# Recurrent block and first part of the attention rewritten in order and buffers, with all value tiles kept in the first part

## What was changed

- Recurrent block. The padded copy of x goes away: ScalarE makes the first tap from PSUM, and VectorE makes the other three taps straight from PSUM, with three small instructions at the seam of the two halves. The x tile so holds its PSUM pair until its convolution is done. The gates move to pairs 2 and 3, and the order of a step becomes x(n), gates(n-1), y(n), then all o tiles of that step. ScalarE does the first tap ahead of tanh; VectorE does convolution of block n and the first gate product of block n-1 by turns, then the o residuals and scans. `l_xc` has four buffers. Only two of the four first norms stand ahead of the block; the other two come after its first x and y tiles.
- Attention part one. The compression weights W1, the masks and tables, `keep`, `addc` and the zeroing of QA are issued ahead of the norm or early in part one; wtok, W2 and the position rows later. The queries of steps 0 and 1 are now tiles at the end of part one, each emptied half by ScalarE and half by VectorE. SBUF buffers are laid out anew for it.
- Attention part two. In the first four steps (qt = 0) ScalarE, not VectorE, empties the fill tiles selt and ot. All sixteen value tiles are in part one, as they were.

```diff
 def lru_order():
 
     order = []
@@ -341,18 +347,24 @@
         order.append((what, a, b, pair))
     o = 0
     for n in range(LN + 1):
-        if n >= 1:
+        if n == 0:
             for u in range(2):
-                tile("r", n - 1, u, 0)
-                tile("i", n - 1, u, 1)
-                if 6 <= n <= 8:
-                    for _ in range(3 if n < 8 else 2):
-                        tile("o", 0, o, o % 2)
-                        o += 1
+                tile("x", 0, u, u)
+                tile("y", 0, u, 2 + u)
+            continue
         if n < LN:
-            for i, what in enumerate(("x", "y")):
-                for u in range(2):
-                    tile(what, n, u, 2 * i + u)
+            for u in range(2):
+                tile("x", n, u, u)
+        for u in range(2):
+            tile("r", n - 1, u, 2)
+            tile("i", n - 1, u, 3)
+        if n < LN:
+            for u in range(2):
+                tile("y", n, u, 2 + u)
+        if 6 <= n <= 8:
+            for _ in range(6 if n < 8 else 4):
+                tile("o", 0, o, o % 2)
+                o += 1
...
+def lru_conv(s, n, u):
+
+    return 9 * (s * LN + n) + (3 if u == 0 else 9)
+
+
 def lru_taken(K, s, tile):
 
     what, a, b = tile[:3]
     U = s * 2 * LN + 2 * a + b
     if what == "x":
-        return K.l_tap, U + 1
+        return K.l_conv, lru_conv(s, a, 1) - (1 if b == 0 else 0)
...
+                act.wait_ge(K.l_tile, lru_done(s, "x", n, u))
+                if n >= 2:
+                    act.wait_ge(K.l_ix, U - 3)
+                e.activation(out=K.l_xc[(2 * n + u) % 4][:], in_=K.pair[u], func=AF.Identity, scale=K.lvec[:, n, 3:4], bias=K.lvec[:, n, 4:5]).then_inc(K.l_tap, 1)
...
-                e.activation(out=K.l_xpad[u][:, 3:3 + HT], in_=ps, func=AF.Identity).then_inc(K.l_evac, 1)
...
-    def conv(n):
-        for u in range(2):
-            U = s * 2 * LN + 2 * n + u
+    def conv(n, u):
+
+        ps, xc = K.pair[u], K.l_xc[(2 * n + u) % 4]
+        at = lru_conv(s, n, u) - (3 if u == 0 else 6)
+        dve.wait_ge(K.l_tap, s * 2 * LN + 2 * n + u + 1)
+        for back in (1, 2, 3):
+            w = K.lvec[:, n, 3 - back:4 - back]
             if u == 1:
-
-                dve.wait_ge(K.l_evac, U)
-                if n >= 1:
-                    dve.wait_ge(K.l_conv, 3 * (U - 2) + 3)
-                e.tensor_copy(out=K.l_xpad[1][:, 0:3], in_=K.l_xpad[0][:, HT:HT + 3]).then_inc(K.l_halo, 1)
-                dve.wait_ge(K.l_halo, s * LN + n + 1)
+                dve.wait_ge(K.l_conv, at)
+                e.scalar_tensor_tensor(out=xc[:, 0:back], in0=K.pair[0][:, HT - back:HT], scalar=w, in1=xc[:, 0:back], op0=ALU.mult, op1=ALU.add).then_inc(K.l_conv, 1)
+                at += 1
             else:
-                dve.wait_ge(K.l_padz, s + 1)
-            dve.wait_ge(K.l_evac, U + 1)
-            dve.wait_ge(K.l_tap, U + 1)
-            for j, k in enumerate((2, 1, 0)):
-                dve.wait_ge(K.l_conv, 3 * U + j)
-                e.scalar_tensor_tensor(out=K.l_xc[u][:], in0=K.l_xpad[u][:, k:k + HT], scalar=K.lvec[:, n, k:k + 1],
-                                       in1=K.l_xc[u][:], op0=ALU.mult, op1=ALU.add).then_inc(K.l_conv, 1)
+                dve.wait_ge(K.l_conv, at)
+            e.scalar_tensor_tensor(out=xc[:, back:HT], in0=ps[:, 0:HT - back], scalar=w, in1=xc[:, back:HT], op0=ALU.mult, op1=ALU.add).then_inc(K.l_conv, 1)
+            at += 1
+
+    def intake(m, u):
+
+        U = s * 2 * LN + 2 * m + u
+        dve.wait_ge(K.l_tanh, 2 * U + 2)
+        dve.wait_ge(K.l_conv, lru_conv(s, m, u))
+        e.scalar_tensor_tensor(out=K.l_ig[u][:], in0=K.l_ig[u][:], scalar=1.0, in1=K.l_xc[(2 * m + u) % 4][:], op0=ALU.add, op1=ALU.mult).then_inc(K.l_ix, 1)
...
+        for u in range(2):
+            if n == 0 and u == 1:
+                norm_vector(K, dve, s, 0, 2)
+                norm_vector(K, dve, s, 0, 3)
+            if n < LN:
+                conv(n, u)
+            if n >= 1:
+                intake(n - 1, u)
...
+    [("gt", h, 0) for h in range(2)] + [("q", k, j) for k in range(2) for j in range(2)]
...
-WCH_HERE = [0, 1, 12, 13, 2, 3, 14, 15]
+WCH_HERE = [0, 1, 12, 13, 2, 3, 14, 15, 4, 5, 6, 7]
...
+        elif kind == "q":
+            ps = bank(tile)
+            u = 8 + 2 * a + b
+            pe.wait_ge(*wch_landed(K, s, u))
+            for kc in range(KC):
+                mm = e.matmul(ps[:], lhsT=K.wch[u % 3][:, kc, :], rhs=K.xn[:, kc, tsl(0)], start=(kc == 0), stop=(kc == KC - 1))
+            mm.then_inc(K.n_p, 1)
...
 def nsa1_gpsimd(K, pool, s):
     e = pool.e
+
     pool.wait_ge(K.f_tile, ffn_done(2 * s, "b", FJ - 1, 1))
-    for u in range(8):
-        if u >= 3:
-            was = WCH_HERE[u - 3]
-            pool.wait_ge(K.n_p, P_N * s + P_AT[("kv", was, 3) if was < 4 else ("kk", was - 12, 3)] + 1)
+    for u in range(3):
+        e.dma_start(out=K.wch[u][:], in_=K.nsa_wch[WCH_HERE[u]]).then_inc(K.d_wch[u], 16)
+    pool.wait_ge(K.f_act_done, 48 * (2 * s + 1))
+    for kvi in range(2):
+        e.dma_start(out=K.W1[:, kvi], in_=K.nsa_w1[kvi]).then_inc(K.d_nw1, 16)
+    e.dma_start(out=K.keep[:], in_=K.c_keep).then_inc(K.d_nkeep, 16)
+    e.dma_start(out=K.addc[:], in_=K.c_addc).then_inc(K.d_nkeep, 16)
+    e.dma_start(out=K.ident[:], in_=K.c_ident).then_inc(K.d_ntab, 16)
+    e.dma_start(out=K.negI[:], in_=K.c_negI).then_inc(K.d_ntab, 16)
+    e.dma_start(out=K.maskD[:], in_=K.c_maskD).then_inc(K.d_ntab, 16)
+    e.dma_start(out=K.maskE[:], in_=K.c_maskE).then_inc(K.d_ntab, 16)
+    e.memset(K.QA[64:96], 0.0).then_inc(K.n_pzero, 1)
+    pool.wait_ge(K.xn_done, after_norm(K, s, 2))
+    e.dma_start(out=K.posP[:], in_=K.nsa_posP).then_inc(K.d_nw1, 16)
+    for u in range(3, 12):
+        pool.wait_ge(K.n_p, P_N * s + P_AT[last_of_chunk(u - 3)] + 1)
         e.dma_start(out=K.wch[u % 3][:], in_=K.nsa_wch[WCH_HERE[u]]).then_inc(K.d_wch[u % 3], 16)
-        if u == 2:
-            pool.wait_ge(K.xn_done, after_norm(K, s, 2))
-            for kvi in range(2):
-                e.dma_start(out=K.W1[:, kvi], in_=K.nsa_w1[kvi]).then_inc(K.d_nw1, 16)
-            e.dma_start(out=K.posP[:], in_=K.nsa_posP).then_inc(K.d_nw1, 16)
+        if u == 5:
             e.dma_start(out=K.wtok[:], in_=K.nsa_wtok).then_inc(K.d_wtok, 16)
             e.dma_start(out=K.W2k[:], in_=K.nsa_w2k).then_inc(K.d_nw2, 16)
             e.dma_start(out=K.W2v[:], in_=K.nsa_w2v).then_inc(K.d_nw2, 16)
             for g in range(4):
-                e.dma_start(out=K.KA[64:128, 0, g, :], in_=K.c_krow).then_inc(K.d_krow, 16)
                 e.dma_start(out=K.KA[64:73, 1, g, :], in_=K.c_krow[0:9]).then_inc(K.d_krow, 16)
                 e.dma_start(out=K.KCT[64:73, g, :], in_=K.c_kcrow).then_inc(K.d_krow, 16)
+        if u == 7:
+            for g in range(4):
+                e.dma_start(out=K.KA[64:128, 0, g, :], in_=K.c_krow).then_inc(K.d_krow, 16)
+            pool.wait_ge(K.n_pzero, s + 1)
+            query_rows(K, pool, s, 0)
+            query_rows(K, pool, s, 1)
+        if u == 9:
+
+            pool.wait_ge(K.n_p, P_N * s + P_AT["hid", 1, 1] + 1)
+            e.dma_start(out=K.maskC[:], in_=K.c_maskC).then_inc(K.d_ntab, 16)
...
+            todo += [Fill("q", k + 2, j, qt == 0) for j in range(2)]
+        outs = [Fill("w", qt - 1, 4 * g + m, False) for m in range(4)] if qt > 0 and g < 2 else []
+        turns = [Fill("ot", k - 1, kk, qt == 0) for kk in range(2)] if k > 0 else []
         todo += turns + outs if g == 0 else outs + turns
         if k + 1 < len(STEPS):
-            todo.append(new("selt", k + 1))
-        todo.sort(key=lambda f: f.kind == "selt")
-        for i, f in enumerate(sorted(f.i for f in todo)):
-            todo[i].i = f
+            todo.append(Fill("selt", k + 1, 0, qt == 0))
...
+            elif f.kind == "selt":
+                e.activation(out=K.QA[96:128, f.a % 3, :, :], in_=K.psum[7][96:128].unsqueeze(1).to_broadcast([32, 4, TT]), func=AF.Identity).then_inc(K.fill_act, 1)
+            elif f.kind == "ot":
+                e.activation(out=K.oTq[:, 2 * (f.a % 4) + f.b, :], in_=K.psum[7], func=AF.Identity).then_inc(K.fill_act, 1)
...
-    p_emptied(K, pool, s, P_TILES[-1])
-    e.dma_start(out=K.ident[:], in_=K.c_ident).then_inc(K.d_ntab, 16)
-    e.dma_start(out=K.negI[:], in_=K.c_negI).then_inc(K.d_ntab, 16)
-    e.dma_start(out=K.maskD[:], in_=K.c_maskD).then_inc(K.d_ntab, 16)
-    e.dma_start(out=K.maskE[:], in_=K.c_maskE).then_inc(K.d_ntab, 16)
-    e.dma_start(out=K.maskC[:], in_=K.c_maskC).then_inc(K.d_ntab, 16)
-    e.dma_start(out=K.keep[:], in_=K.c_keep).then_inc(K.d_nkeep, 16)
-    e.dma_start(out=K.addc[:], in_=K.c_addc).then_inc(K.d_nkeep, 16)
-    e.memset(K.QA[64:96], 0.0).then_inc(K.n_pzero, 1)
-    pool.wait_ge(K.n_pzero, s + 1)
-
-    def qrow(k):
-        qt, g = STEPS[k]
-        if k >= 3:
-            pool.wait_ge(K.c_score, s * N_CH + LAST_OF[k - 3] + 1)
```

(125 more changed lines are left out.)

70 lines of the change are left out of this document (32 added, 38 removed).

## What the kernel has to compute

```python
def rglru_mixer(x, w_in, conv_w, conv_b, gate_w, gate_b, a_param, w_out):
    y_br, x_br = jnp.split(x @ w_in, 2, axis=-1)            # width 1280 each
    y_br = jax.nn.gelu(y_br)
    xc = causal_dwconv(x_br, conv_w, conv_b)                # 4 taps along time
    xb = xc.reshape(B, S, LRU_BLOCKS, LRU_BLOCK_W)          # 10 blocks of 128
    g = jnp.einsum('bsnc,gncd->gbsnd', xb, gate_w).reshape(2, B, S, LRU_WIDTH)
    r_gate, i_gate = jax.nn.sigmoid(g + gate_b[:, None, None, :])
    log_a = -LRU_C * r_gate * jax.nn.softplus(-a_param)
    a = jnp.exp(log_a)
    bterm = jnp.sqrt(-jnp.expm1(2.0 * log_a)) * i_gate * xc
    h = linear_scan(a, bterm)                               # h[t] = a[t] h[t-1] + bterm[t]
    return (h * y_br) @ w_out

# h = x (2048 tokens, width 1024)
# layer 0: h += rglru_mixer(rmsnorm(h)); h += conv_ffn(rmsnorm(h))
# layer 1: h += nsa_mixer(rmsnorm(h));   h += conv_ffn(rmsnorm(h));  out = rmsnorm(h)
# nsa_mixer: projections to q, three pairs of k and v, and gates; the first pair goes
# through a small MLP over blocks of 32 tokens ("compress"); then attention over the
# compressed blocks, over the 8 best blocks of 64, and over a window of 512;
# the three outputs are gated, summed and projected.
# conv_ffn: width 3072, gated, with a causal 3-tap convolution.
```

## Where the time went without the edit

| | |
|---|---|
| time, median of 3 runs | 4774.77 us (4773.79 to 4775.64) |
| profiled execution, its own time | 4777.99 us |
| its span in the trace, slowest of 8 cores | 4776.9 us (fastest 4755.8) |
| busy: TensorE, VectorE, ScalarE | 3967.4, 2632.7, 2247.5 us |
| mean granted TensorE clock | 0.928 |
| granted clock, feed-forward, 500 to 900 us | 1.00 |
| granted clock, recurrent block, 100 to 450 us in pieces of 50 | 0.74, 0.84, 0.77, 0.83, 0.90, 0.77, 0.79 |
| starts of the first convolution tap in the chain of waits, steps without o tiles | 96.64, 126.50, 156.36, 186.60, 216.46 us |
| the same, across the three steps with o tiles | 216.46, 263.12, 308.33, 346.13 us |

### One profiled run, no edit

How to read it: one execution, slowest core, us unless ns; L and a number is a source line. 1 busy time by engine, 2 the same in 40 slices (tenths; PEclk the granted TensorE clock), 3 DMA queues, 4 the chain that set the end, 5 groups by cost and what they waited for, 6 DMA issues and landing times.

```text
span 4776.9 us, 68906 instructions; the slowest of 8 cores (4755.8 to 4776.9 us)
## 1 busy us (share of the span) xinstructions
PE 3967.4 (83%) x25268; PEld 1938.0 (41%) x25268; DVE 2632.7 (55%) x4026; ACT 2247.5 (47%) x2318; POOL 265.4 (6%) x484
## 2 busy tenths in 40 slices
PE   4676999977788897999855769999777888879997
PEld 1232444423555563444312224444335555534443
DVE  4656555642755534565656665556437554345656
ACT  5755423232667793322356543332335677843232
POOL 0000000011000000000000000000110000000000
PEclk9787999988999998999977889999889999989998
DMA  4110322131212102212341102221322121022121
GB/s 98 24 22 9 49 41 40 29 48 29 32 25 31 24 13 44 47 31 43 76 100 22 22 9 49 43 37 29 50 31 32 25 29 27 10 49 45 27 49 71
DMA packets 82456, 180.55 MB, mean 38 GB/s; under 512 B 11656, under 2 KB 16008, under 8 KB 81360
## 3 DMA queue, kind: packets, MB, share of 16 engines
q0 software_dynamic: 64480, 142.38, 19.0%
q1 hardware_dynamic: 17648, 33.75, 2.4%
HBM read 301.67 MB, written 16.78 MB: 67 GB/s over the span
## 4 chain that ended last, share of the span: by engine, by line
PE 65%; DVE 17%; issue 8%; ACT 7%; DMA 3%; DVEq 1%; POOL 0%; ACTq 0%; SPq 0%; POOLq 0%
PE pp L660 26%; PE pp L670 13%; PE pp L1214 4%; PE pp L1235 3%; PE pp L428 3%; DVE xn L286 3%; PE pp L1255 2%; DVE l_xc L510 2%; PE pp L1212 2%; PE pp L844 2%; DVE l_r L536 2%; PE pp L1253 1%; PE pp L866 1%; DMA n_wch<-nsa_wch 1%; PE pp L269 1%
## 5 line engine op out<-in xcount | busy, mean ns | idle before, releaser
L660 PE MATMUL pp<-xn,f_win 128*128 128x512 bf16 x6144 | 1330.0, 379 | 0.2 <-DMA f_win<-ffn_win 0.2
L1282 ACT ACTIVATE n_pT<-pp 128x1024 bf16<-128x1024 f32 x888 | 871.1, 1024 | 341.6 <-PE pp L1214 97.5
L660 PEld LDWEIGHTS pp<-xn,f_win 128*128 128x128 bf16 x6144 | 601.4, 98 | 727.0 <-issue 3.4
L734 DVE SCALAR_TENSOR_TENSOR f_ac<-f_apad,fvec,f_ac 128x1024 f32<-128x1024 f32 x384 | 493.1, 1284 | 643.6 <-ACT f_ac L692 622.5
L689 ACT ACTIVATE f_apad<-pp 128x1024 f32<-128x1024 f32 x192 | 197.0, 1026 | 1157.7 <-PE pp L660 1157.7
L670 PE MATMUL pp<-f_act,f_wo 128*128 128x512 bf16 x3072 | 684.5, 384 | 53.9 <-DVE hT L722 30.6
L722 DVE TENSOR_TENSOR hT<-hT,pp 128x1024 f32<-128x1024 f32 x384 | 465.6, 1220 | 163.9 <-PE pp L670 163.3
L670 PEld LDWEIGHTS pp<-f_act,f_wo 128*128 128x128 bf16 x3072 | 300.9, 99 | 429.9 <-issue 79.1
L1214 PE MATMUL pp<-n_QA,n_KA 128*128 128x512 bf16 (+3 forms) x1280 | 356.4, 351 | 25.9 <-ACT n_pT L1282 10.7
L1235 PE MATMUL pp<-n_Vaug,n_pT 128*128 128x65 bf16 x6592 | 343.9, 195 | 25.0 <-DVE n_otmp L1367 15.5
L1235 PEld LDWEIGHTS pp<-n_Vaug,n_pT 128*128 128x128 bf16 x6592 | 300.2, 99 | 149.2 <-issue 42.6
(11 more groups left out here) (163 smaller groups left out, 3961.9 us busy)
## 6 DMA issues: line engine op xcount, KB each, us to landing
f_win<-ffn_win POOLq DMA_DIRECT2D x96, 512.0 KB, 5.2
n_wch<-nsa_wch POOLq DMA_DIRECT2D x144, 256.0 KB, 3.8
f_wo<-ffn_wout POOLq DMA_DIRECT2D x96, 256.0 KB, 6.0
hT<-xT SPq DMA_DIRECT2D x8, 2048.0 KB, 30.0
outT<-xn SPq DMA_DIRECT2D x8, 2048.0 KB, 9.8
l_win<-lru_win POOLq DMA_DIRECT2D x20, 512.0 KB, 5.9
l_wo<-lru_wout POOLq DMA_DIRECT2D x20, 256.0 KB, 6.4
n_W<-nsa_w POOLq DMA_DIRECT2D x4, 1024.0 KB, 13.4
```

The source lines that it names most:

```text
L660: mm = e.matmul(ps[:, tsl(t)], lhsT=K.f_win[a % 2][:, kc, col:col + 128], rhs=K.xn[:, kc, tsl(tt)], start=(kc == 0), stop=(kc == KC - 1))
L734: e.scalar_tensor_tensor(out=K.f_ac[k % 3][:], in0=K.f_apad[j % 2][:, c + u * HT:c + (u + 1) * HT], scalar=K.fvec[:, L, j, c:c + 1], in1=K ...
L1282: e.activation(out=K.pT[ch.n % 3][:], in_=K.pair[ch.n % 2], func=AF.Exp).then_inc(K.c_exp, 1)
```

## Measured

The edit saved 4.5% of the run time.

The changed kernel takes 4558.55 us (median; 4558.15 us at best) against 4775.2 us, a ratio of 0.9547 with a 95% interval of 0.9525 to 0.9569: 217 us faster, where 4560 us was forecast. Some executions had the cores of one die at a lower granted clock and are left out of the ratios; where an experiment's own times suffer from that, its cores 0 to 3 (die 0) are compared, whose median span was 4764.3 us before and 4545.7 us after.

A forecast was written before the change was run, and what follows sets the result against it. The recurrent step was taken as a loop of waits with no engine full; once opened, ScalarE bounds it. Terms 60 + 20 + 25 + 8 = 113 us a sequence, 226 for two, gave 4549 us; forecast 4560, range 4500 to 4645.

The forecast's parts named there:

- ScalarE sets the step: Recurrent block: with the loop of waits opened, ScalarE's work of 21.5 us a step sets the step's length.
- With waits, about 25 us a plain step: Recurrent block: a plain step of 29.9 us falls to about 25, ScalarE's 21.5 us of work plus waits.
- Seven plain steps, 5 us less in each: Recurrent block: seven plain steps each lose 5 us, 35 us a sequence.
- The three steps with o tiles: Recurrent block: steps of 46.7, 45.2 and 37.8 us fall to about 36, 36 and 32, another 25 us.
- The fourth weight chunk: Attention part one: TensorE's 23.37 us stand for a chunk behind W1 and wtok loses about 20 us with W1 loaded ahead.
- Queries, tables and zeroing: Attention, last gates to last early query product: 34 us falls to about 9 with four query tiles straight behind, 25 us gained.
- The small term: Moving selt and ot to ScalarE and splitting the first norms brings perhaps 8 us a sequence.
- The way to the other side: Recurrent block: x holding its PSUM pair and TensorE's lower clock make plain steps 36 us; about 4800 us; slower overall 0.03.
- waits unseen: Whole kernel: some gain slips back in waits not seen, so 4560 us was forecast where the terms gave 4549.

## Afterwards

### Why the prediction was right, and where its terms were off

**The cause.** Most of the gain, 121 of 219 us on die 0 (the median span of cores 0 to 3), is the recurrent block: with the whole old block in the changed kernel that much came back. There the gain hangs on the new order of a step, in which one block of 128 channels is taken in: ScalarE's first convolution tap of block n now comes ahead of tanh and the exponentials of block n-1. With the order of ScalarE and VectorE alone put back, a plain step (one without tiles of the output projection, "o tiles") went from 21.3 to 28.7 us and the kernel lost 142.8 us on die 0, more than the whole old block costs. So the order was needed; the new buffers under it were kept in that run, and the order without them was not run. Two dead copies a step put back on ScalarE cost 23.7 us of die 0. Most of the rest is in the attention's first part. With all of its big loads put back behind the norm the kernel lost 37 us, with the tables, the zeroing and the query rows put back about 30 us. Of the 97 us of die 0 outside the block that leaves 20 to 30, which no run took apart.

**"ScalarE sets the step": right.** It is busy for 49.62 of 50 us, and two more copies of 1.0 us a step lengthened a step by 1.8 us (21.3 to 23.1). The work forecast, 21.5 us a step, was also about what the trace shows: 49.62 of 50 us busy at 21.2 us a step is 21.0 us.

**"With waits, about 25 us a plain step": wrong by 4 us.** A plain step took 21.1 to 21.5 us. I added 3.5 us for waits, but there is next to none: ScalarE is given its inputs so early that 50 us hold 0.4 us of idle time. Its instructions even overlap: two exponentials of 1.23 to 1.24 us start 1.13 to 1.15 us apart. The Trainium skill, ScalarE: Activation LUTs, What ACT_TABLE_LOAD costs, states that back-to-back activations overlap by about 93 ns. The trace agrees, with about 0.1 us.

**"Seven plain steps, 5 us less in each": wrong the other way.** Only five distances between first taps are plain. They gave 42.8 us (149.7 down to 106.9), where seven at 5 us were to give 35. The three steps with o tiles gave 24.0 us for 25 forecast (36, 36 and 32 forecast; 35.5, 37.8 and 32.4 measured). Against that, the way from the last taps to the feed-forward grew from 97.9 to 104.2 us. Since a tap now comes ahead of the gates of the block before, more work is left behind the last tap. I had no term for that. The misses nearly cancelled: 62.7 us in the first sequence for 60 forecast.

**The fourth weight chunk: 20 us forecast, 18.0 measured (23.37 down to 5.38).** This is TensorE's stand on core 5 for a weight chunk issued behind the loads W1 and wtok. The amount was about right; the cause as told, that loading W1 ahead frees it, was too narrow. With W1 alone put back the stand grew by 1.6 us on core 0 (3.74 to 5.35); with W1, wtok, W2 and the position rows all put back it was 22.65 us. What counts is the sum in the queue: about 4.4 MB were issued ahead of a 256 KB chunk (2048 + 1120 + 1024 KB and small rows). Whether wtok and the rows without W1 would have cost much was not run. The products behind the shorter stand ran faster, 7.07 us for 32 where it was 9.19, a gain of 2.1 us that the forecast had no term for. The Trainium skill, DMA: Bandwidth & Descriptors, Two DMAs through the same engine are not ordered, says that within one queue of one engine descriptors start in order. The trace agrees: on core 0 the chunk took 22.65 us from issue to landing behind those loads and 3.74 us without them.

**Queries, tables and zeroing: 25 us forecast, 20.5 measured.** From the last gate products to the first scores it was 35.4 us on core 5, the slowest core, and is 15.0; on the other cores 19.9 to 23.9 us went. Counted from the end of the gates, I had 9 us for four query tiles straight behind them, and it was 13.1. The fourth has to wait for its chunk (5.22 us in the chain), since the ring of weight chunks has three buffers, and its eight products took 2.67 us behind that wait where core 0's took 1.89. On core 0 this way went from 36.0 to 12.6 us: putting the tables, zeroing and query rows back cost 13.4 us of those 23.4, and by subtraction the new place of the query tiles and their emptying hold the other 10.0.

**The small term: 8 us forecast, for moving the emptying of the attention's fill tiles selt and ot to ScalarE and for splitting the first norms.** Part two gave 7.0 us in the first sequence. That selt and ot on ScalarE earned it was not run alone. The split of the first norms brought ScalarE's very first tap forward from 69.4 to 58.4 us, but that of the second half came later, at 83.1 us where it was 74.0, and the first tap of step 1 came forward only from 95.3 to 93.2 us. The split was not run alone either.

**The way to the other side,** a plain step of 36 us and a kernel of about 4800 us, rested on x holding its PSUM pair through the convolution. That mechanism is real: with the old order TensorE stood 8.62 us a step for it. In the changed kernel it costs nothing: in three plain steps the trace shows no wait of TensorE for a convolution, and the granted clock was 0.93 in the window from 150 to 200 us, where it was 0.84 (TensorE busy 43.64 us there, and 33.19 before).

The total, 113 us a sequence forecast, was 110.4 in the first and 109.1 in the second. Its closeness owes something to luck: a plain step was 4 us shorter than forecast, and two fewer were plain. The forecast of 4560 us also had 11 us taken off the gain for waits unseen, a number that no row gave.

### What to carry to other kernels

Find the loop of waits before counting work. Where three engines are each 64 to 79% busy, taking work off one gains little by itself (with the old order of a step, all the rest of the new block was worth 1.2 us a plain step); letting the next block's first instruction go ahead of this block's tail gained 7.4 us of a 28.7 us step here. A buffer held longer (x's PSUM pair) is free only as long as its refill has slack, so change holding time and order together. And price a load by all that stands before it in its queue, not by the one load that looks large: with 2 MB of the 4.4 put back the wait grew by 1.6 us, with all of it by 18.9.

### What the runs showed of the hardware

- With the taps' order put back, the other parts of the new recurrent block (direct taps, own gate pairs, no copies, split first norms, o tiles grouped behind y) made the kernel 21.5 us slower than the whole old block on die 0, though they remove two ScalarE instructions a step.
- VectorE's taps read from PSUM cost what they cost from SBUF: 1276 ns (128x1021 to 128x1023, PSUM) and 1284 ns (128x1024, SBUF). The seam instructions of 1 to 3 columns took 218 ns each.
- Behind a stand of 22.65 us TensorE needed 5.46 us for 13 products of 128x512, and 2.96 us behind one of 3.74 us: a long stand costs more than its length. The granted clock of those products was 0.54, close to the lower of TensorE's two levels (1.2 of 2.4 GHz), and 1.00 behind the short stand. In the kernel before, behind 22.86 us on core 0, it was 4.54 us at 0.65.
